# An S5 scan over odd steps alone, in a two-layer decoder step

### Which function is being tuned?

```python
ab, bb = discretize(a_re, a_im, log_dt, b_re, b_im)   # complex, 64 groups of 64 states
bu = einsum('bsgw,gpw->bsgp', u, bb)                  # 16 channels into 64 states
bu[:, 0] += ab * h0
h = scan(lambda prev, cur: ab * prev + cur, bu)       # along the 256 steps
y = einsum('bsgp,gwp->bsgw', h, c).real + d * u
return y, h[:, -1]
```

### What does the change do?

Only odd steps are scanned: 16 chunks of 8 odd steps. For these TensorE adds (aB)u of the preceding even step to Bu in the same accumulation, and ScalarE copies 136 columns instead of 264. VectorE multiplies B by a (five operations), and 16 more transposes and four copies turn the result. Even outputs come from (Ca) times the state of the odd step before and from (CB)u: TensorE makes the 32x32 blocks of CB, GpSimd sets them into 128x128 diagonal blocks, and VectorE makes Ca (six operations per half). The attention takes its turn after each third operation of the scan and the bisection after 32 of 54, instead of after each second step and each step. The core of the diff:

```diff
-CH = 16
-NC = SEQ // CH
+CH = 8
+NC = SEQ // (2 * CH)
+ODD = SEQ // 2
+HW = NC + ODD + NS
...
+                    w_in_blocks(U + 5, 1)
+                    pe.wait_ge(bbar_ready, 3)
+                    pe.wait_ge(irot_used, 9)
+                    for g in range(4):
+                        if g == 2:
+                            w_in_blocks(U + 6, 1)
+                        if g >= 2:
+                            pe.wait_ge(s5_copied, g + 3)
+                        for j in range(4):
+                            f = 4 * (g % 2) + j
+                            m = nc.tensor.transpose(side[2 + g % 2][:, j * P:(j + 1) * P],
+                                                    braw[:, g // 2, 4 * f:4 * f + 4, :].rearrange("p s w -> p (s w)"), ident)
+                        m.then_inc(bbt_ready, 1)
+                    w_in_blocks(U + 7, 1)
+                    pe.wait_ge(cneg, 1)
+                    pe.wait_ge(s5_copied, 7)
+                    for f in range(8):
+                        for c in range(2):
+                            for q in range(4):
+                                m = mm(side[2][32 * q:32 * q + 32, 32 * f:32 * f + 32], bbar[:, c, 4 * f + q, :], cc[:, c, 4 * f + q, :],
+                                       start=c == 0, stop=c == 1)
+                    m.then_inc(bbt_ready, 1)
+                    pe.wait_ge(s5_copied, 9)
+
+                    pe.wait_ge(iroped, 11)
...
-                        for v in range(2 * HALF):
-                            c, q = v // 4 % 2, v % 4
-                            f, r = 4 * half + v // 8, 32 * q
-                            if v >= 4 and q == 0:
-                                pe.wait_ge(bu_copied, 32 * half + v)
-                            mm(side[q][:, 0:T], bbt[r:r + 32, c, f, :], proj[r:r + 32, U + f, :],
-                               start=True, stop=True).then_inc(bu_ready, 1)
-                            if q == 3:
-                                at = v // 4 * share
-                                while at < v // 4 * share + share:
-                                    n = min(v // 4 * share + share, (at // 8 + 1) * 8) - at
-                                    w_in_piece(block + at // NT, at % NT, n)
-                                    at += n
+                        for v in range(HALF // 2):
+                            c, f = v % 2, 4 * half + v // 2
+                            if v:
+                                pe.wait_ge(bu_copied, 32 * half + 4 * v)
+                            for q in range(4):
+                                r = 32 * q
+                                mm(side[q][:, 0:ODD + NS], bbt[r:r + 32, c, f, :], proj[r:r + 32, U + f, ODD:T], start=True, stop=False)
+                            for q in range(4):
+                                r = 32 * q
+                                mm(side[q][:, 0:ODD], bbt2[r:r + 32, half, c, v // 2, :], proj[r:r + 32, U + f, 0:ODD],
+                                   start=False, stop=True).then_inc(bu_ready, 1)
+                            at = v * share
+                            while at < v * share + share:
+                                n = min(v * share + share, (at // 8 + 1) * 8) - at
+                                w_in_piece(block + at // NT, at % NT, n)
+                                at += n
...
+                        pe.wait_ge(dmat_ready, 1)
+                        for fl in range(4):
+                            f = 4 * half + fl
+                            mm(side[fl][:, 0:ODD], dmat[:, f, :], proj[:, U + f, 0:ODD], start=True, stop=False)
+                        pe.wait_ge(cca_ready, half + 1)
                         pe.wait_ge(scan_done, half + 1)
                         for fl in range(4):
-                            f = 4 * half + fl
-                            for q in range(4):
-                                for c in range(2):
-                                    tile = 4 * f + q
-                                    m = mm(side[fl][32 * q:32 * q + 32, 0:T], cc[:, c, tile, :], hh[:, tile - HALF * half, c, :],
-                                           start=c == 0, stop=c == 1)
+                            for c in range(2):
+                                for q in range(4):
+                                    tile = 16 * half + 4 * fl + q
+                                    mm(side[fl][32 * q:32 * q + 32, ODD:T], cc[:, c, tile, :], hh[:, 4 * fl + q, c, NC:HW],
+                                       start=False, stop=False)
+                            for c in range(2):
+                                for q in range(4):
+                                    m = mm(side[fl][32 * q:32 * q + 32, 0:ODD], cca[half][:, c, 4 * fl + q, :], hh[:, 4 * fl + q, c, 0:ODD],
+                                           start=False, stop=c == 1)
                             m.then_inc(y_ready, 1)
...
-                            af(hh[:, v // 8 * 4 + v % 4, v // 4 % 2, :], side[v % 4][:, 0:T], ACT.Copy).then_inc(bu_copied, 1)
+                            af(hh[:, v // 8 * 4 + v % 4, v // 4 % 2, NC:HW], side[v % 4][:, 0:ODD + NS], ACT.Copy).then_inc(bu_copied, 1)
...
+                    lows_to(28)
+                    a_r, a_i = (apow[:, kind, 0, :] for kind in range(2))
+                    by_a = pw.rearrange("p (s w) -> p s w", s=ST)
+                    st.link(tt(braw, bbar, a_r.unsqueeze(2).unsqueeze(1).to_broadcast([P, 2, ST, 32]), ALU.mult))
+                    st.link(tt(by_a, bbar[:, 1], a_i.unsqueeze(2).to_broadcast([P, ST, 32]), ALU.mult))
+                    st.link(tt(braw[:, 0], braw[:, 0], by_a, ALU.subtract))
+                    lows_to(29)
+                    st.link(tt(by_a, bbar[:, 0], a_i.unsqueeze(2).to_broadcast([P, ST, 32]), ALU.mult))
+                    tt(braw[:, 1], braw[:, 1], by_a, ALU.add).then_inc(bbar_ready, 1)
                     lows_to(30)
+                    dve.wait_ge(bbar_ready, 3)
...
+                            turn()
+                            st.link(tt(m, was, coef.unsqueeze(3).to_broadcast([P, 2, ST, n]), ALU.mult))
+                            own, crossed = (m[:, kind].rearrange("p (s c) n -> p s c n", c=2) for kind in range(2))
+                            turn()
+                            st.link(tt(cur, cur, own, ALU.add))
+                            turn()
+                            st.link(tt(cur, cur, crossed[:, :, ::-1, :], ALU.add))
...
+                        st.link(v.memset(hh[:, :, :, 0:1], 0.0))
+                        fma(hh[:, :, :, NC + ODD:HW], hs[:, tiles, :, 1:NS + 1], one_coef[half], NS)
                         for j in range(1, CH):
-                            turn()
-                            fma(hh[:, :, :, NC * j:NC * j + NC], hh[:, :, :, NC * j - NC:NC * j], near[:, 0], NC)
-
+                            fma(step(j), step(j - 1), near[:, 0], NC)
+
+                        ends = step(CH - 1)
                         for k in range(4):
-                            back, ends = 1 << k, SEQ - NC
-                            turn()
-                            fma(hh[:, :, :, ends + back:SEQ], hh[:, :, :, ends:SEQ - back],
+                            back = 1 << k
+                            fma(ends[:, :, :, back:NC], ends[:, :, :, 0:NC - back],
                                 near[:, CH - 1] if k == 0 else far_coef[:, k - 1], NC - back)
 
-                        last = hh[:, :, :, SEQ - NC:SEQ - 1]
-                        for j in range(CH):
-                            turn()
-                            if j < CH - 1:
-                                fma(hh[:, :, :, NC * j + 1:NC * j + NC], last, near[:, j], NC - 1)
-                        v.tensor_copy(hs[:, tiles, :, :], hh[:, :, :, SEQ - 1:T]).then_inc(hs_saved, 1)
+                        before = hh[:, :, :, 1:NC]
+                        st.link(v.tensor_copy(before, ends[:, :, :, 0:NC - 1]))
+                        for j in range(CH - 1):
+                            fma(step(j)[:, :, :, 1:NC], before, near[:, j], NC - 1)
+                        v.tensor_copy(hs[:, tiles, :, :], hh[:, :, :, NC + ODD - 1:HW]).then_inc(hs_saved, 1)
+
+                    def c_by_a(half):
+                        tiles = slice(HALF * half, HALF * half + HALF)
+                        a_r, a_i = (apow[:, kind, 0, tiles].unsqueeze(2).to_broadcast([P, HALF, 32]) for kind in range(2))
+                        own, product = cca[half], spare.rearrange("p (s w) -> p s w", w=32)
+                        for kind in range(2):
+                            st.mark(tt(own[:, kind], cc[:, kind, tiles], a_r, ALU.mult))
+                        st.link(tt(product, cc[:, 1, tiles], a_i, ALU.mult))
+                        st.link(tt(own[:, 0], own[:, 0], product, ALU.add))
+                        st.link(tt(product, cc[:, 0, tiles], a_i, ALU.mult))
+                        tt(own[:, 1], own[:, 1], product, ALU.subtract).then_inc(cca_ready, 1)
+
+                    def bisect_at(n):
+
```

(108 more changed lines are left out.)

### What does the profiler show before the change?

The page is one execution under the profiler, slowest core; times in us unless marked ns, Lnnn a source line. Parts: engine busy times, 40 slices in busy tenths (PEclk is TensorE's granted clock), DMA queues, the critical chain, the costliest instruction groups (busy, mean ns, idle before and its releaser), DMA issues. The chain is left out here.

```text
span 3013.6 us, 58619 instructions
## 1 busy us (share of the span) xinstructions
PE 2976.0 (99%) x23480; PEld 2851.8 (95%) x23480; DVE 1966.5 (65%) x3145; ACT 1249.4 (41%) x1763; POOL 253.7 (8%) x239
## 2 busy tenths in 40 slices
PE   8999999999999999999999999999999999999999
PEld 7988888999999999999999888889999999999999
DVE  7669788577665545555576697985776565455653
ACT  4443334543544333434344433344444543333332
POOL 4420001300000000000034200013000000000000
PEclk9999999999999999999999999999999999999999
DMA  7557444755655655556555573446555556455564
GB/s 263 170 156 200 138 143 162 235 169 174 201 181 182 202 167 180 182 183 206 185 203 172 159 200 122 155 165 221 181 182 191 184 182 202 163 183 183 181 207 137
DMA packets 150623, 546.45 MB, mean 181 GB/s; under 512 B 19872, under 2 KB 25632, under 8 KB 149952
## 3 DMA queue, kind: packets, MB, share of 16 engines
q1 hardware_dynamic: 137728, 507.40, 50.6%
q0 software_dynamic: 12096, 35.67, 4.7%
q10 hardware_dynamic: 640, 1.16, 0.1%
HBM read 536.95 MB, written 7.21 MB: 181 GB/s over the span
## 5 line engine op out<-in xcount | busy, mean ns | idle before, releaser
L1840 DVE TENSOR_TENSOR w_ffn_low<-ring_ffn,w_ffn_high 128x1024 fp32r<-128x1024 f32 (+1 forms) x480 | 638.6, 1331 | 457.1 <-ACT w_ffn_high L1344 457.1
L1344 ACT ACTIVATE w_ffn_high<-ring_ffn 128x1024 fp32r<-128x1024 f32 (+1 forms) x480 | 548.0, 1142 | 641.8 <-PE main L1053 638.9
L1051 PE MATMUL main<-x_ffn_high,w_ffn_high 128*128 128x264 f32 x2816 | 791.7, 281 | 0.0
L1052 PE MATMUL main<-x_ffn_low,w_ffn_high 128*128 128x264 f32 x2816 | 791.3, 281 | 0.0
L1053 PE MATMUL main<-x_ffn_high,w_ffn_low 128*128 128x264 f32 x2816 | 791.3, 281 | 0.0
L1051 PEld LDWEIGHTS main<-x_ffn_high,w_ffn_high 128*128 128x128 f32 x2816 | 526.6, 187 | 0.1
L1052 PEld LDWEIGHTS main<-x_ffn_low,w_ffn_high 128*128 128x128 f32 x2816 | 526.6, 187 | 0.1
L1053 PEld LDWEIGHTS main<-x_ffn_high,w_ffn_low 128*128 128x128 f32 x2816 | 526.6, 187 | 0.0
L1051 PE MATMUL main<-hidden_high,w_ffn_high 128*128 128x264 f32 x1408 | 395.6, 281 | 0.0
L1052 PE MATMUL main<-hidden_low,w_ffn_high 128*128 128x264 f32 x1408 | 395.6, 281 | 0.0
L1053 PE MATMUL main<-hidden_high,w_ffn_low 128*128 128x264 f32 x1408 | 395.6, 281 | 0.0
(11 more groups left out here) (375 smaller groups left out, 4819.1 us busy)
## 6 DMA issues: line engine op xcount, KB each, us to landing
ring_ffn<-in_w_up SPq DMA_DIRECT2D x352, 512.0 KB, 3.3
ring<-in_w_in SPq DMA_DIRECT2D x260, 512.0 KB, 3.9
ring_ffn<-in_w_down SPq DMA_DIRECT2D x128, 704.0 KB, 4.1
ring<-in_w_br SPq DMA_DIRECT2D x64, 512.0 KB, 3.2
ring<-in_w_out SPq DMA_DIRECT2D x64, 512.0 KB, 3.3
w_low<-in_w_in POOLq DMA_DIRECT2D x20, 512.0 KB, 6.9
ring<-in_w_glu SPq DMA_DIRECT2D x16, 512.0 KB, 3.9
out_x<-x SPq DMA_DIRECT2D x7, 528.0 KB, 5.9
```

The costliest lines, as they stand in the source:

```text
L1051: mm(out, wfh[:, slot, w], high[:, kk, :], start=kk == 0, stop=False)
L1052: mm(out, wfh[:, slot, w], low[:, kk, :], start=False, stop=False)
L1344: af(wfh[:, s, 0:cols], ring_ffn[:, s, 0:cols], ACT.Copy).then_inc(high_ready, 1)
L1840: tt(wfl[:, s, 0:cols], ring_ffn[:, s, 0:cols], wfh[:, s, 0:cols].bitcast(F32), ALU.subtract).then_inc(low_ready, 1)
```

### What were the times without the change?

| | us |
| --- | --- |
| three timed runs, median | 3014.87 (3014.24 to 3016.17) |
| span of the profiled execution | 3013.6 |
| TensorE busy | 2976.0 (99%) |
| VectorE busy | 1966.5 (65%) |
| ScalarE busy | 1249.4 (41%) |
| GpSimd busy | 253.7 (8%) |

### What was expected?

The prediction took TensorE to bound the kernel: about 12 us per layer lost against 6 gained, so 6 lost per layer, 12 in two layers, a little less if passes overlap. It gave 3023 us, range 3007 to 3036.

### What happened to the run time?

Run time stayed within half a per cent, up by 0.35%.

The changed kernel takes 3025.12 us (median of 6 runs, 3024.48 to 3029.54), against 3015.74 us before (3014.24 to 3016.34 over the 6 runs taken for this comparison). The ratio is 1.0035 with a 95% interval of 1.0023 to 1.0046: slower, by 9.4 us. The profiled execution spans 3022.8 us against 3013.6.

The account below looks back on a forecast made before the run.

Parts of the forecast that it names:

- VectorE's saving lies nearly all off the path: Both scans: VectorE loses some 41 us per scan, 160 us in all, nearly all of it not on TensorE's path.
- only TensorE's waits return: Per layer: 3.0 us for attention probabilities, 0.8 for counts, perhaps 3 of small bisection gaps; counted as 6 us gained.
- TensorE's preparation of the new terms: New TensorE work on the path: sixteen transposes 2.3 us, 64 small products of (CB) 3 us, wait for their copy 1.
- One microsecond more for each half's outputs: Output matmuls: twice as many records half as long, plus four full-width products, add about 1 us per half.
- 3 us per layer for Bu in two passes: Bu on TensorE: feeding it in two passes adds perhaps 0.2 us in each of 16 groups, 3 us.
- 1.5 us for the five operations of (aB): Before the rotary steps: five VectorE operations stand ahead of what TensorE waits for, costing 1.5 us.
- passes that overlap: Closing allowance: the loss of 12 us in two layers would be a little less if passes overlap.

### Why was the forecast close and its terms were not?

The forecast was 3023 us, slower; measured were 3025.12 us, against 3015.74 us before. The main cause of the outcome is that TensorE sets the time: scanning 19 steps per half instead of 35 shortens VectorE's work by about 70 us per layer in the two stretches and returns only 8.3 us per layer of pauses of TensorE (with the shorter scan and its closer turns of bisection and attention, and none of the new work, the kernel took 2998.82 us against 3015.16 us), while the new terms lengthen TensorE's path by 12.3 us per layer. Of these 12.3 us, 7.8 us are waits for VectorE: the new operations were put in three blocks ahead of things that TensorE needs. With the three blocks moved elsewhere and no work taken away, the kernel took 3009.30 us, faster than the 3015.16 us before the change.

Point by point:

- That VectorE's saving lies nearly all off the path, and that only TensorE's waits return: right. The term was put at 6 us per layer (its parts, 3.0, 0.8 and 3, add to 6.8) and measured 8.27; how much of it the closer turns gave is open. The attention's stretch gave 4.31 us where the profile named 3.0, and the bisection with its tail gave 3.96 where the forecast had 0.8 and about 3 hidden ones.
- TensorE's preparation of the new terms, put at 2.3 for transposes, 3 for small products and 1 for a wait, 6.3 us: too high. It measured 3.53; the 3 and the 1 us stood on no row. Eight transposes took 0.87 us in the chain, the 128 records of the small products 1.24, and the wait 0.48. On the timeline of the changed kernel:

```profile
1619.45 1.03 PE L747 MATMUL side<-consts,proj 128*128 128x128 f32 x8
1626.15 1.03 PE L747 MATMUL side<-consts,proj 128*128 128x128 f32 x8
1632.95 1.30 PE L756 MATMUL side<-cc,proj 128*32 128x32 f32 x128
1634.72 2.08 PE L774 MATMUL side<-arena,qb 128*32 128x512 f32 x16 [0.48 <-ACT direct L1208]
```

  128 records in 1.30 us are 10 ns each, against 109 ns for each transpose of 128 columns (eight in 0.87 us of the chain). The Trainium skill, "TensorE: Matmul & The Clock Gate", Part 3, says that matmuls of 32 columns of weights at different positions of the array run concurrently; these products go to four positions in turn, and the rate fits that, though no run here puts them at one position.
- One microsecond more for each half's outputs: right for the first, 0.98 us (4.43 to 5.41); the stage behind the second grew by 0.4.
- 3 us per layer for Bu in two passes (0.2 us in each of 16 groups, a figure from no row): wrong. The first Bu took 22.82 us against 23.21, so the second pass cost nothing on balance there; ScalarE's copies of 136 columns instead of 264 took 0.29 us instead of 0.40, and TensorE's one named wait for them in that stretch shrank from 1.4 to 0.9 us. The second Bu grew by 3.98 us, but with the second half's Ca moved away it took 24.38 us, so none of that was the passes.
- 1.5 us for the five operations of (aB) ahead of the rotary steps: the mechanism was right, the size was 2.28.
- The making of Ca, six operations twice per layer: the step that was missing. The sum has no term for it and gives no reason, and it cost 1.50 us ahead of the norms' reciprocal and 3.98 us ahead of a low part.

So per layer the gain was put 2.3 us too low, the preparation 2.8 too high, the outputs 0.6 too high, the passes 3 too high, (aB) 0.8 too low, and 5.5 us were not seen; these errors nearly cancel, to a net loss put at 6 us against a measured 4.6.

The sum is loose as well. Its losses add to 12.8 us and stand as about 12, its gains to 6.8 and stand as 6. The net 12 us in two layers would give 3027 us; the 3023 takes off 4 more, for passes that overlap, and no row gives that figure. That the forecast came within about 2 us is therefore in part luck, and no sign that the terms were known.

### What carries over to other kernels?

Work taken from an engine that is not the bottleneck returns only the waits that it caused; measure them with a kernel that leaves the work out before building the replacement (here 16.3 us came back where VectorE was busy 1805.0 us instead of 1966.5). New work on such an engine is free only at the places where it has slack: look, for each new block, at which low part, reciprocal or product stands directly behind it and who waits for that. Compare stages by the starts of their first matmuls, since the named waits showed only part of what came back here (4.5 us per layer, against 8.2 by the times).

### What did the runs show of the hardware?

A short pause of TensorE can be followed by a lower clock, and then costs more than its length. The rotary stage has two pauses, 1.32 and 0.47 us, in the changed kernel and in the kernel with the second half's Ca moved behind the attention's rotary operations alike. In the changed kernel's profiled execution the clock stayed at 1.00 behind them; in the other's first layer it fell, and in its second layer, behind the same pauses, it did not. Windows of 2 us of that first layer (the number before the last two is the granted clock):

```profile
98.00:100.00 2.00, 0.68 (x7) 0.49 (x5) 2.00 (x4) 0.00 (x1) 0.00 (x0) 1.00 0.59 225
100.00:102.00 2.00, 1.53 (x6) 1.01 (x7) 1.93 (x6) 0.00 (x0) 0.00 (x0) 0.88 0.00 0
102.00:104.00 2.00, 2.00 (x11) 2.00 (x11) 1.93 (x6) 0.00 (x0) 0.00 (x0) 0.50 0.00 0
104.00:106.00 2.00, 2.00 (x11) 1.79 (x11) 0.78 (x3) 0.00 (x0) 0.94 (x1) 0.77 0.23 49
```

At 0.50, that is 1.2 of 2.4 GHz, the units' matmuls start each 0.22 us, where the changed kernel's start each 0.12 us. From the second pair of rotary matmuls to the units behind the third pair, the stretch took 4.24 us (101.10 to 105.34) against 2.67 in the changed kernel (101.18 to 103.85): 1.6 us more, by the clock alone. The profiled execution of the kernel with all blocks moved, its longest at 3014.62 us, shows a fall in another pause, 3.03 us for gathered keys (a wait of 0.9 to 1.5 us in the profiled executions of the other kernels):

```profile
584.00:586.00 2.00, 0.46 (x4) 0.24 (x2) 0.51 (x2) 1.06 (x1) 0.95 (x1) 1.00 0.39 117
586.00:588.00 2.00, 0.51 (x3) 0.52 (x4) 1.15 (x1) 0.00 (x0) 1.80 (x1) 0.65 0.87 322
588.00:590.00 2.00, 2.00 (x11) 2.00 (x10) 0.00 (x0) 1.10 (x2) 0.62 (x2) 0.50 0.52 158
```

Over whole executions the mean clock was below 1.000 in 8 of 10 with the rotary pauses and the second half's Ca moved, in 3 of 10 with all blocks moved, and in none of 19 of the kernel before. It was so in 4 of 6 of the changed kernel. The two executions at 1.000 with the second half's Ca moved took 3015.80 and 3016.01 us, and the two of the changed kernel 3024.56 and 3025.03 us; the others of both took up to 3021.79 and 3029.54 us, though the changed kernel's shortest, 3024.48 us, was among those below 1.000. So part of the time seems to come and go with the clock; that the rotary pauses are behind it is not shown beyond the one profiled execution. The Trainium skill, "TensorE: Matmul & The Clock Gate", Part 1, says that the gate has two levels and follows how busy TensorE has been; the traces here show both levels, 1.00 and 0.50, and one fall behind short pauses and one within a longer pause.
